# Expert passes of three with four 32-column array tiles in place of passes of two with two 64-column tiles

## The edit

The first experts stage takes three experts in a pass, 11 passes (the last with two). Each expert has 32 slots on an array tile of 32 columns. The fourth tile, called the spill tile, holds slots 33 to 64 of that expert of the three which has most tokens; its matmuls read that expert's weights at an offset that TensorE loads into a register once in a pass. Routing works out, with more VectorE steps, who owns the spill tile and the offset. A place of the ring holds 3 MB, and there are five places; three loads are issued in the mixer, one with the routing and one behind the output projection. The first gather is for one pass, the others for up to four. The general stage now follows when an expert has more tokens than its tiles hold. The experts stages of the second block keep passes of two.

```diff
-                o(tt(k.gates[:, :, 0:NE], s1[:], s2, ALU.add))
+                if ex.ways == 2:
+                    o(tt(ex.gates, s1[:], s2, ALU.add))
+                else:
+                    for n in range(3):
+                        m3 = len(range(n, NE, 3))
+                        o(tt(ex.base(ex.gates)[:, :, 0:m3, n], s1[:, :, n:NE:3], s2[:, :, n:NE:3], ALU.add))
                 dve.wait_ge(s_sel, 1)
                 dve.wait_ge(s_pos, 1)
-                pl = k.place[:, :, 0:NE]
-                o(stt(out=pl, in0=pp[:, 0:NJ], scalar=1.0, in1=sel[:], op0=ALU.add, op1=ALU.mult))
-                o(ts(pl, pl, -1.0, None, ALU.add))
-                o(nc.vector.tensor_reduce(k.count[:], pp[:, NJ], AX.X, ALU.max))
+                if ex.ways == 2:
+                    pl = ex.place
+                    o(stt(out=pl, in0=pp[:, 0:NJ], scalar=1.0, in1=sel[:], op0=ALU.add, op1=ALU.mult))
+                    o(ts(pl, pl, -1.0, None, ALU.add))
+                    o(nc.vector.tensor_reduce(k.count[:], pp[:, NJ], AX.X, ALU.max))
+                else:
+                    def by_pass(t):
+                        return t.rearrange("p j (n q) -> p j n q", q=3)
+
+                    own = ex.owner
+                    own3 = own.rearrange("p (n q) -> p n q", q=3)
+                    pl, sp_pl, sp_g = ex.base(ex.place), ex.spill(ex.place), ex.spill(ex.gates)
+                    o(stt(out=key[:], in0=pp[:, NJ], scalar=4.0, in1=tie[:], op0=ALU.mult, op1=ALU.add))
+                    o(nc.vector.tensor_reduce(top[:], key[:].rearrange("p (n q) -> p n q", q=3), AX.X, ALU.max))
+                    o(tt(own3, key[:].rearrange("p (n q) -> p n q", q=3), bc(top[:], 2, 3), ALU.is_equal))
+                    o(stt(out=owned[:], in0=pp[:, 0:NJ], scalar=1.0, in1=sel[:], op0=ALU.add, op1=ALU.mult))
+                    o(ts(pl, by_pass(owned[:]), -1.0, None, ALU.add))
+                    o(tt(owned[:], owned[:], bc(own, 1, NJ), ALU.mult))
+                    o(nc.vector.tensor_reduce(sp_pl, by_pass(owned[:]), AX.X, ALU.add))
+                    o(ts(sp_pl, sp_pl, -1.0 - ex.cap, None, ALU.add))
+                    o(stt(out=key[:], in0=own, scalar=-float(ex.cap), in1=pp[:, NJ], op0=ALU.mult, op1=ALU.add))
+                    o(nc.vector.tensor_reduce(k.count[:], key[:], AX.X, ALU.max))
+                    o(stt(out=top[0:1], in0=own3[0:1, :, 2], scalar=2.0, in1=own3[0:1, :, 1], op0=ALU.mult, op1=ALU.add))
+                    o(ts(ex.spill_at[:], top[0:1], float(ex.chunk // 3), None, ALU.mult))
+                    o(tt(by_pass(owned[:]), ex.base(ex.gates), bc(own3, 1, NJ), ALU.mult))
+                    o(nc.vector.tensor_reduce(sp_g, by_pass(owned[:]), AX.X, ALU.add))
...
-    def __init__(self, k, before, tag, H, first, batch, w_gate, w_up, w_down):
-        self.tag, self.H, self.HT, self.dram = tag, H, H // P, (w_gate, w_up, w_down)
+    def __init__(self, k, before, tag, H, first, batch, w_gate, w_up, w_down, ways=2):
+        self.k, self.tag, self.H, self.HT, self.dram = k, tag, H, H // P, (w_gate, w_up, w_down)
+        self.ways, self.tiles, self.cap = ways, (2 if ways == 2 else 4), (CAP if ways == 2 else CAP // 2)
+        self.passes = -(-NE // ways)
         self.batches = [list(range(first))] + [
-            list(range(p, min(p + batch, NE // 2))) for p in range(first, NE // 2, batch)]
+            list(range(p, min(p + batch, self.passes))) for p in range(first, self.passes, batch)]
         self.widest = max(len(b) for b in self.batches)
         self.batch_of = {p: (n, b.index(p)) for n, b in enumerate(self.batches) for p in b}
-        self.parts = 2 * KC * H // CHUNK
+        self.chunk = CHUNK if ways == 2 else ways * KC * H
+        self.parts = ways * KC * H // self.chunk
         self.of_pair = [(what, n) for what in range(3) for n in range(self.parts)]
...
-        self.room = 8 if H == H1 else RING
+        self.room = 5 if ways == 3 else RING
...
-    def weights(self, i, e, c):
-
+    def experts(self, p):
+
+        return range(self.ways * p, min(self.ways * (p + 1), NE))
+
+    def weights(self, i, e, c, first, end, spill=None):
+
+        p = i // len(self.of_pair)
         what, _ = self.of_pair[i % len(self.of_pair)]
         r = self.rows(what)
-        if self.whole(i // len(self.of_pair)):
-            return self.places[(i + e) % self.room].rearrange("p (c n) -> p c n", c=2 * r)[:, c]
-        return self.places[i % self.room].rearrange("p (e c n) -> p e c n", e=2, c=r)[:, e, c]
+        if self.ways == 3:
+            n = self.H if what < 2 else D
+            one = r * n
+            if e == 0:
+                at = (i % self.room) * self.chunk + c * n + first
+                return self.k.room[:, bass.ds(spill + at, end - first)]
+            e = min(e - 1, len(self.experts(p)) - 1)
+            return self.places[i % self.room][:, e * one + c * n + first:e * one + c * n + end]
+        if self.whole(p):
+            return self.places[(i + e) % self.room].rearrange("p (c n) -> p c n", c=2 * r)[:, c, first:end]
+        return self.places[i % self.room].rearrange("p (e c n) -> p e c n", e=2, c=r)[:, e, c, first:end]
 
...
-    NI = NE // 2
+    NI, NT, TW = ex.passes, ex.tiles, ex.cap
...
+                def tile(q, of, lhsT, rhs, **flags):
+                    if q == 3:
+                        flags["tile_position"] = (0, 3 * TW)
+                    return mm(of[q * TW:(q + 1) * TW], lhsT, rhs, **flags)
+
+                def hidden(p, what, out, spill):
 
...
-                            for e in range(2):
-                                at = q * P + e * CAP
-                                last = mm(out[e * CAP:(e + 1) * CAP, 0:H], xg(part * r + c)[:, 0, at:at + CAP],
-                                          ex.weights(i, e, c), start=(part + c == 0),
-                                          stop=(part == steps - 1 and c == r - 1))
+                            for e in range(NT):
+                                at = q * P + e * TW
+                                last = tile(e, out[:, 0:H], xg(part * r + c)[:, 0, at:at + TW],
+                                            ex.weights(i, e, c, 0, H, spill), start=(part + c == 0),
+                                            stop=(part == steps - 1 and c == r - 1))
...
-                            for e in range(2):
-                                last = mm(Y[e * CAP:(e + 1) * CAP, n], hidT[:, part * r + c, e * CAP:(e + 1) * CAP],
-                                          ex.weights(i, e, c)[:, n * W:(n + 1) * W],
-                                          start=(part + c == 0), stop=ends)
+                            for e in range(NT):
+                                last = tile(e, Y[:, n], hidT[:, part * r + c, e * TW:(e + 1) * TW],
+                                            ex.weights(i, e, c, n * W, (n + 1) * W, spill),
+                                            start=(part + c == 0), stop=ends)
...
-                    hidden(p, 0, G)
+                    spill = None if ex.ways == 2 else pe.value_load(
+                        ex.spill_at[0:1, p:p + 1], min_val=0, max_val=2 * ex.chunk // 3)
+                    hidden(p, 0, G, spill)
...
-                    hidden(p, 1, Up)
+                    hidden(p, 1, Up, spill)
...
-        k.pool = k.sb("pool", [P, POOL_N])
-        k.store = k.sb("store", [P, STORE_N])
+        k.room = k.sb("room", [P, POOL_N + STORE_N])
+        k.pool, k.store = k.room[:, 0:POOL_N], k.room[:, POOL_N:]
...
-        ex = [Experts(k, None, "one", H1, 4, 4, i["moe_w_gate"][0], i["moe_w_up"][0], i["moe_w_down"][0])]
+        ex = [Experts(k, None, "one", H1, 1, 4, i["moe_w_gate"][0], i["moe_w_up"][0], i["moe_w_down"][0], 3)]
...
-        ex[0].ring(k.pool, 6)
-        ex[0].ring(k.store, 2)
+        ex[0].ring(k.room, 5)
...
-                ex[0].load(sp, 5)
+                ex[0].load(sp, 3)
...
+                ex[0].slots(k.first_room)
...
-                        ex[0].load(sp, 2)
-
-                    stage_out_route(k, "one", 1.0, rr, rest)
+                        ex[0].load(sp, 1)
+
+                    stage_out_route(k, "one", 1.0, rr, ex[0], rest)
```

More of the change, by code:

```diff
@@ L1571, in load, with stage_out_route @@
             sp.dma_start(self.b[:], w_bias.broadcast_to([P, NG + NE])).then_inc(self.s_rl, 16)
-def stage_out_route(k, tag, alpha, rr, ahead):
+def stage_out_route(k, tag, alpha, rr, ex, ahead):
     nc = k.nc
@@ L1599, in stage_out_route @@
         ge = k.sb(f"gexp_{tag}", [P, NJ, NG])
-        sel = k.sb(f"sel_{tag}", [P, NJ, NE])
+        NS = NE if ex.ways == 2 else ex.passes * ex.ways
+        sel = k.sb(f"sel_{tag}", [P, NJ, NS])
+        if ex.ways == 3:
+            tie, key = (k.sb(f"{n}_{tag}", [P, NS]) for n in ("tie", "owner_key"))
+            top = k.sb(f"owner_top_{tag}", [P, ex.passes])
+            owned = k.sb(f"owned_{tag}", [P, NJ, NS])
         ones, before, rank = (tab[:, OFF[n] - OFF["ones"]:OFF[n] - OFF["ones"] + TABLE[n]]
@@ L1605, in stage_out_route @@
```

(90 more changed lines are left out.)

2 lines of the change are left out of this document (1 added, 1 removed).

## The program it belongs to

```python
order = jnp.argsort(expert_id)              # 512 pairs of token and expert
tok = order // TOP_K
sizes = jnp.bincount(expert_id, length=32)
xs = xt[tok]
hid = jax.nn.silu(lax.ragged_dot(xs, w_gate, sizes)) * lax.ragged_dot(xs, w_up, sizes)
ys = lax.ragged_dot(hid, w_down, sizes) * gate.reshape(-1)[order][:, None]
out = jax.ops.segment_sum(ys, tok, num_segments=T)
```

## Baseline

| what | value |
| --- | --- |
| median of 3 runs | 1864.64 us (1863.21 to 1867.37) |
| profiled execution, span | 1864.7 us |
| PE busy | 1754.5 us (94%) |
| weight loads into the array (PEld) busy | 915.9 us (49%) |
| DVE busy | 696.0 us (37%) |
| ACT busy | 397.5 us (21%) |
| DMA over the span | 583.25 MB, mean 313 GB/s |
| first gate matmul of the first experts stage | at 475.5 us |

### Profiler output for the unedited kernel

The page is one execution under the profiler, slowest core; times in us unless marked ns, Lnnn a source line. Parts: engine busy times, 40 slices in busy tenths (PEclk is TensorE's granted clock), DMA queues, the critical chain, the costliest instruction groups (busy, mean ns, idle before and its releaser), DMA issues. The chain is left out here.

```text
span 1864.7 us, 21051 instructions
## 1 busy us (share of the span) xinstructions
PE 1754.5 (94%) x8700; PEld 915.9 (49%) x8700; DVE 696.0 (37%) x1442; ACT 397.5 (21%) x692; POOL 62.5 (3%) x67
## 2 busy tenths in 40 slices
PE   7999999989999997999999999899799999999895
PEld 6885446764555553564444443344354443444342
DVE  3558776563333344534122222212342222222124
ACT  2421332442222222221111111111111111111111
POOL 0000003400000000200000000000000000000000
PEclk9999999999999998999999999999899999999998
DMA  5353322147799982729799999999697999999995
GB/s 209 136 169 136 135 91 50 47 164 305 288 405 413 421 335 96 275 86 366 325 430 429 429 429 429 429 429 426 260 427 298 428 429 429 429 428 429 429 426 219
DMA packets 74675, 583.25 MB, mean 313 GB/s; under 512 B 19339, under 2 KB 21515, under 8 KB 31437
## 3 DMA queue, kind: packets, MB, share of 16 engines
q1 hardware_dynamic: 69821, 580.20, 75.4%
q10 hardware_dynamic: 4752, 1.61, 0.4%
HBM read 578.61 MB, written 3.15 MB: 312 GB/s over the span
## 5 line engine op out<-in xcount | busy, mean ns | idle before, releaser
L1985 PE MATMUL gate_ps_l<-pool,hT 128*64 128x512 f32 x576 | 151.7, 593 | 8.6 <-DMA pool<-in_expert_w_gate 5.8
L1985 PE MATMUL up_ps_l<-pool,hT 128*64 128x512 f32 x576 | 146.8, 614 | 9.1 <-DMA pool<-in_expert_w_up 7.7
L2011 PE MATMUL y_ps_l<-pool,hidden_l 128*64 128x512 f32 x576 | 145.4, 595 | 2.9 <-ACT hidden_l L2082 2.2
L389 PE MATMUL proj_ps<-pool,hT 128*128 128x512 f32 x288 | 124.6, 592 | 0.0
L2151 DVE SCALAR_TENSOR_TENSOR y_low_l<-y_ps_l,slot_gate_l,y_high_l 128x512 fp32r<-128x512 f32 x64 | 47.9, 750 | 192.4 <-ACT y_high_l L2092 192.4
L381 PE MATMUL proj_ps<-hT,pool 128*128 128x256 f32 x512 | 111.9, 380 | 0.0
L2141 DVE TENSOR_TENSOR hidden_l<-hidden_l,up_ps_l 128x512 f32<-128x512 f32 x32 | 22.0, 688 | 220.2 <-PE up_ps_l L1985 220.2
L381 PEld LDWEIGHTS proj_ps<-hT,pool 128*128 128x128 f32 x512 | 96.9, 190 | 14.8 <-issue 1.8
L1985 PEld LDWEIGHTS gate_ps_l<-pool,hT 128*64 128x64 f32 x576 | 49.7, 137 | 92.3 <-issue 92.3
L1985 PEld LDWEIGHTS up_ps_l<-pool,hT 128*64 128x64 f32 x576 | 46.8, 141 | 89.0 <-issue 89.0
L2092 ACT ACTIVATE y_high_l<-y_ps_l,slot_gate_l 128x512 fp32r<-128x512 f32 x64 | 44.0, 688 | 204.2 <-PE y_ps_l L2011 203.7
(11 more groups left out here) (555 smaller groups left out, 2847.2 us busy)
## 6 DMA issues: line engine op xcount, KB each, us to landing
pool<-in_expert_w_up SPq DMA_DIRECT2D x36, 2048.0 KB, 31.0
pool<-in_expert_w_down SPq DMA_DIRECT2D x36, 2048.0 KB, 30.4
pool<-in_expert_w_gate SPq DMA_DIRECT2D x36, 2048.0 KB, 31.8
pool<-in_w_in_blocks SPq DMA_DIRECT2D x17, 2048.0 KB, 8.0
gate_room<-in_expert_w_gate SPq DMA_DIRECT2D x14, 2048.0 KB, 26.6
store<-in_expert_w_up SPq DMA_DIRECT2D x14, 2048.0 KB, 23.0
pool<-in_moe_w_gate SPq DMA_DIRECT2D x12, 2048.0 KB, 12.6
pool<-in_moe_w_up SPq DMA_DIRECT2D x12, 2048.0 KB, 12.0
```

The source lines that it names most:

```text
L389: last = mm(pp[:, n % 2, j * W:(j + 1) * W], k.hT[:, c, j * P:(j + 1) * P], wbuf[n % 2][:, c, :], start=(c == 0), stop=(c == KC - 1))
L1985: last = mm(out[e * CAP:(e + 1) * CAP, 0:H], xg(part * r + c)[:, 0, at:at + CAP], ex.weights(i, e, c), start=(part + c == 0), stop=(part = ...
L2011: last = mm(Y[e * CAP:(e + 1) * CAP, n], hidT[:, part * r + c, e * CAP:(e + 1) * CAP], ex.weights(i, e, c)[:, n * W:(n + 1) * W], start=(p ...
```

## Measured

Run time stayed within half a per cent, down by 0.45%.

| what | before | after |
| --- | --- | --- |
| median of 15 runs | 1863.56 us | 1855.74 us |
| ratio, 95% interval | | 0.9955 (0.9944 to 0.9965) |
| profiled execution, span | 1864.7 us | 1848.3 us |
| PE busy | 1754.5 us (94%) | 1698.7 us (92%) |
| PEld busy | 915.9 us (49%) | 876.5 us (47%) |

The change makes the kernel about 8 us faster; 24 were forecast. (One of the 15 executions of the changed kernel took 6262 us; nothing here explains it.

The account below looks back on a forecast made before the run. Weight loads were taken to bound the first experts stage: 85 MB at 420 GB/s, 202 us, landing near 677 us, scatter at 682 to 687, some 25 us earlier. Forecast 1841 us, between 1829 and 1866.

Parts of the forecast that it names:

- Four tiles of 32 columns run side by side: First experts stage: a pass of three experts still takes about 13.4 us; rival, two pairs in turn, about 1915 us, slower 0.15.
- The loads then set the end: First experts stage: 85 MB remain after the loads ahead, 202 us at 420 GB/s, so the last weights land near 677 us.
- The short first gather saves about 8 us, and routing gives back 3: Ahead of the first free gate place, where loads resume: about 8 us saved, 3 given back for added VectorE steps.
- From the last down to the scatter 5.2 us: End of the first experts stage: 5.2 us as before, so the stage reaches the first scatter at about 682 to 687 us.
- Nothing behind the stage shrinks or grows much: Code after the first experts stage: its length stays about the same, so the stage's some 25 us carry to the kernel.

## Review

### Why the prediction was right about what limits the stage and wrong about the size

The forecast was 1841 us, a gain of 24 us, from an experts stage 25 us shorter. Measured were 1855.74 against 1863.56 us, a gain of 7.8 us (9.6 us in a second comparison). **The main cause: the stage became bound by its stream of weights, and that stream, which was to resume 5 us earlier than before, resumes 2.8 us later: half clock in the first gather and gate, behind a longer wait for routing, cost 4.3 of the 7.8 us between, and the shorter gather had only half of the forecast saving to give.** That is about half of the 14 to 16 us that are missing. The other half, 7 to 9 us, is lost outside the stage, and its cause is open.

The stage is measured here from the first matmul of the output projection ahead of it to its last add into x, a length that was the same to 0.2 us in both profiles of each kernel that was profiled twice. Counted from that first matmul, the first load that waits for a used place was issued at 59.0 us before (in both profiles) and at 61.8 and 61.9 us after. The stage gained 16.9 us (294.9 to 278.0), 8.1 less than forecast, and the start of the stream, 7.8 us later than forecast, accounts for nearly all of them. When the start was repaired alone, with four more matmuls that keep TensorE busy during routing, the load came at 57.5 us and the stage took 273.8 and 273.6 us: 4.3 us came back, as many as the load came earlier.

Point by point:

- *Four tiles of 32 columns run side by side.* Right. Down of three experts and a spill tile took 3.64 us, of two experts 3.65 us, and with a third of the weights left out a whole pass took 13.4 us without a wait for them, as before. The Trainium skill, "TensorEngine Tiling (Array Packing)", section Theoretical Speedup, gives up to 4 times for a dimension of at most 32; against the two tiles of before, twice the matmuls in the same time is in line with that. The register's offset on the spill tile's weights shows no cost in a pass.
- *The loads then set the end.* Right. TensorE waits 37.8 us for weights in the stage, the DMA engines move 417 to 427 GB/s in nearly every slice of 7.5 us, and with a third of the weights left out, TensorE's work unchanged, the stage was 51.2 us shorter.
- *The short first gather saves about 8 us, and routing gives back 3.* This is the step that failed: the gather saved 0.8 us. First, the gather of before was put at 12.7 us, by adding the busy times of two groups whose records overlap; from its first matmul to the first gate it was 7.7 us (467.8 to 475.5). A short gather at full clock takes 3.7 us, so at most 4 us could be saved there. Second, the longer routing brought the gather 1.9 us later, not 3. Third, and not foreseen: ahead of the gather TensorE has no work for 4.0 us, and the granted clock then is 0.50 (1.2 in place of 2.4 GHz) from about 473 to 483 us. So the gather took 6.9 us, and the first gate, up to the load that its end releases, 5.4 in place of 3.7. In sum 0.8 us were saved, 1.9 lost in routing and 1.7 in the gate: the 2.8 us by which the stream resumes later. With TensorE kept at work during routing the clock stayed at 1.00, and gather and gate took 3.7 us each, 4.9 us less; the load came 4.3 us earlier, as the gather began 0.6 us later. That is still 3.5 us later than forecast, since the gather had 4 us to give and not 8. Before, TensorE idled 1.9 us ahead of the gather, and the clock stayed at 1.00. The Trainium skill, "TensorE: Matmul & The Clock Gate", section "What's actually happening", has it that "the default state is throttled, and activity releases the throttle"; the runs agree in that the clock fell after the 4.0 us without work and stayed up when most of them were filled.
- *From the last down to the scatter 5.2 us.* Right: 5.2 us (693.22 to 698.45).
- *Nothing behind the stage shrinks or grows much.* This failed too: the stage's 16.9 us shrink to 8 or 10 in the medians. From the last add of the stage to the last such add of the kernel it was 1132.6 and 1126.3 us in two profiles of before, 1130.6 and 1135.6 us in two of the changed kernel, and 1137.5 us in the one with all waits filled, though no edit touches that code. In one profile a part of it was seen: the first gather and gate of the second block's experts at a clock of 0.50, and the stream behind them resuming 3.3 us later, in a stage that took 458.1 instead of 454.7 us. With all waits filled that stage took 460.8 us although its stream resumed on time, so there is another part. The amount of half clock does not explain the difference between the kernels either: added up from windows of 28 us, it is about 37 us in the shorter and 44 us in the longer profile of both, and at like amounts the changed kernel takes 3 to 4 us more behind the stage. With the start repaired the second block's stage took 454.0 us in both profiles, and the kernel 9.3 us less than the changed one, of which only 4.3 are in the stage that the repair touches. Why the untouched stages differ is open; that they come to meet the clock differently when they begin earlier or later, or that their tiles lie elsewhere in memory than before, was not tested.

Nor did the half clock do harm wherever it appeared. Inside the stage TensorE's waits also let it fall (0.83 to 0.91 in six of eight windows of 20 us), and filling the waits with spare matmuls held it at 1.00 in six of the eight. The DMA rate stayed at 420 GB/s, the stream ended at the same time as with the start alone, and the stage became 4.1 us longer than with the start alone, by the spare matmuls of the last pass. The Trainium skill, "TensorE: Matmul & The Clock Gate", section "HAM oscillation — how this bites in real kernels", counts a loss of that kind in each wait for DMA, in a kernel of its own. Here the measurement decides otherwise: in this stage a clock that fell in the waits for the stream cost nothing, and only the half clock ahead of the stream's first release was paid for.

### What to carry to other kernels

When a change makes TensorE faster in a stage whose loads are nearly as long, work out the stage anew as a stream: when its first buffer comes free, how many bytes are left, and what is left behind the last byte. Whatever lies ahead of the first release is then on the critical path microsecond for microsecond (4.3 us for 4.3 us here), a longer routing chain on VectorE too; if it leaves TensorE idle, look at the granted clock of the matmuls behind it. And busy times of groups that alternate are not to be added: read a stage's length from the start of its first instruction and of the next stage's first.

### What the runs showed of the hardware

- Four column tiles of 32, in float32 with 512 moving columns, keep pace with two tiles of 64: 3.64 and 3.65 us for the down product.
- 4.0 us without work were followed by about 10 us at a clock of 0.50, during which TensorE was busy without a break (2.00 of 2.00 us in the windows from 473 to 481 us). With matmuls in that gap, which left 1.1 us of it, the clock stayed at 1.00.
- The idle time right ahead does not tell the clock alone: ahead of the second block's first gather it was 0.78 us in each profile with all weights, and in one of them the clock fell to 0.50 there.
- Within one kernel the shortest executions had a higher mean granted clock than the longest: 0.987 at 1858.71 us and 0.983 at 1870.36 us before, 0.984 at 1851.15 us and 0.975 at 1862.71 us with all waits filled.
- A stage of untouched code, the second block's first experts stage, differed by up to 8.7 us between profiles of different kernels (452.1 to 460.8 us) and by up to 3.4 us between two of the same kernel. So a change of 8 us in a kernel of 1860 is read from the stage itself (294.9 twice before, 278.0 and 278.1 after), not from one execution's span.
